# Recurrent stage of a hybrid decoder layer: two transposes interleaved by head, the key norms moved one level earlier

## The chip, the cores and the metric

The kernel runs on one NeuronCore of one Trainium2 chip. The metric is the device time of one execution in microseconds (us); the kernel before is given by the median of three executions.

## The reference

One decoder layer over 1024 tokens with 1024 channels: an RMSNorm and one combined projection; two token mixers, NSA attention and RWKV-7; a gated merge and output projection; a hierarchical mixture of experts; a final RMSNorm. The change touches only the RWKV-7 mixer. It has 8 heads of 64 channels:

```python
def rwkv7_mixer(p, mu, w0, w2, a0, a2, g2, k_k, k_a, r_k, ln_w, ln_b):
    ...
    w_log = -jax.nn.softplus(-(w0 + jnp.tanh(xw) @ w2)) - 0.5
    decay = jnp.exp(-jnp.exp(w_log.astype(f32)))
    a = jax.nn.sigmoid(a0 + xa @ a2)
    g = jax.nn.sigmoid(xg) @ g2
    kk = heads(k * k_k)
    kk = kk / jnp.maximum(jnp.linalg.norm(kk, axis=-1, keepdims=True), 1e-12)
    k = k * (1 + (a - 1) * k_a)
    ...
    def step(state, inp):
        r_t, w_t, k_t, v_t, kk_t, a_t = inp
        sa = jnp.einsum('bhvk,bhk->bhv', state, -kk_t)
        state = state * w_t[:, :, None, :] + sa[..., None] * (kk_t * a_t)[:, :, None, :] \
            + v_t[..., None] * k_t[:, :, None, :]
        return state, jnp.einsum('bhvk,bhk->bhv', state, r_t)
```

All arithmetic is float32.

## The kernel before

The program is a row of stages with a barrier between them: norm, the recurrence (`stage_recur`), projections, attention, merge, output projection, routing, experts, combination. The projection stage issues its own loads only after the recurrence has ended (its first DMA stands at 610.94 us in the timeline, the last operation of the recurrence ends at 609.42 us).

`stage_recur` handles the 8 heads as 4 pairs. A pair `p` fills the 128 partitions: head 0 in partitions 0 to 63, head 1 in 64 to 127. The 1024 tokens are 16 chunks of 64 tokens, in two lanes of 8 chunks (`x` is the lane). PSUM has 8 banks: three for each lane (`3 * x + 0, 1, 2`) and two (6 and 7) for everything that is done for the next pair `q = p + 1`. A float32 matmul of the source appears in the trace as two LDWEIGHTS and two MATMUL instructions.

Every engine runs a list that is written out by hand, and the engines meet in semaphores. For a pair the list of TensorE is:

- The turning. `turn_a`, `turn_bk` and `turn_v` transpose a, then b and k, then v of each chunk by multiplying with the identity. `turn_bk(p, x, j)` (L398) does head `j`: 8 chunks, each a stationary operand of 64 partitions by 128 columns and 64 moving columns, into bank `3 * x + j`. It is called with j = 0, then with j = 1. ScalarE copies the banks out (`tok_a` L661, `tok_bk` L666, `tok_v` L672). From the second pair on, both engines also finish the group norm of lane 1 of the pair before in this stretch: `variance(p - 1, 1)` (L538) on TensorE, and `y_roots(p - 1, 1)` on ScalarE (a logarithm L718 and an exponential L721, each behind a table load), whose results fill the places of `y_ln` and `y_root`.
- `grams` (L422): products of chunks, here head 0 and head 1 alternate, with the same stationary operand as in `turn_bk` and 128 moving columns, again into banks `3 * x + j`.
- The matrix inverse in five levels: in each, `level_x` (L457) for both lanes, a copy by ScalarE (`copy_x`, L695), `level_t` (L471, L476), and additions by VectorE. Behind each level TensorE does work for the next pair in banks 6 and 7: behind level 1 and 2 the low-rank products, behind level 3 `key_norm(q)` (L361) and the first four of the eight matmuls of `project(q, T_R, 0)` (L335), behind level 4 the other four, behind level 5 the eight of `project(q, T_R, 1)`.
- `apply_t`, `state_parts`, `own_outputs` (L510), and the chain over the 16 chunks, with the projections of v for the next pair between its steps.

The key norm of pair `q` goes so: `key_squares(q)` on ScalarE (L641) writes the squares of `kk` to `ksq_buf`, which is slot 1 of the tile `bk` (runs of 64 elements with a stride of 192); `key_norm(q)` sums them over a head; `key_max(q)` on VectorE (L873) copies the sums out of banks 6 and 7; and `key_root(q)` on ScalarE (L655, L657) takes a logarithm and an exponential of 1024 columns, each with a table load. VectorE's `delta_factors(q)` behind level 5 uses the result. In ScalarE's list `key_root(q)` stands behind level 4, after the copy of the first half of T_R (L626), and ahead of the copies of level 5; `decays(q)`, three exponentials (L645 to L647), stands behind the copies of level 3. `project(q, T_R, h)` may start once `key_max` has emptied its bank.

The last pair has no next pair, and so none of this.

## Time and profile before

| | |
|---|---|
| median of three executions | 1975.93 us (1974.32 to 1976.76) |
| the profiled execution, its own time | 1974.93 us |
| span of its trace | 1973.1 us |
| mean granted TensorE clock | 0.938 of 2.4 GHz |
| TensorE matmuls busy | 1778.9 us, 90% of the span |
| ScalarE busy | 546.2 us, 28% |
| VectorE busy | 704.7 us, 36% |
| the recurrence in the trace | about 59.8 to 609.4 us |

All times inside the program are of the profiled execution, counted from the start of the span. In a timeline row the first number is the start and the second is how long the row's instructions took from the first start to the last end; "x64" is their number, and the bracket is the idle time of the engine before them and what ended it. PE is TensorE's matmuls, PEld its weight loads, DVE VectorE, ACT ScalarE. A matmul's end is modelled, so the distance from one row's start to the next row's start tells the pace better than the second number does. A window row has its stretch, its length, the busy time and (x) the number of instructions of PE, PEld, DVE, ACT and POOL, the granted TensorE clock as a share of 2.4 GHz (PEclk), and the share and rate of the DMA engines.

### The profile page before, as it was taken

The page shows a single profiled execution, that of the slowest core. Times are in us where ns is not written, and L with a number is a line of the kernel's source. Part 1 is how long each engine was busy: PE and PEld are TensorE (multiplying, and loading weights), DVE is VectorE, ACT ScalarE, POOL GpSimd, SP SyncE. Part 2 cuts the span into 40 slices and gives each one's busy share as a digit, 9 for nine tenths or more (in the row PEclk, how much of TensorE's full clock was granted, in tenths as well). Part 3 has the DMA queues.
Part 4 walks back from the last instruction along what each step waited for, and adds up shares of the span by engine and source line. Part 5 has one row for each costly group of instructions (what it writes and reads, how often), then busy time and mean ns, then how long its engine had stood idle before and what let it go on. Part 6 is the DMA issues. An engine that isn't in the chain of part 4 may idle for free. (4 is left out here: it accounts for less than half of the span.)

```text
span 1973.1 us, 33919 instructions
## 1 busy us (share of the span) xinstructions
PE 1778.9 (90%) x14404; PEld 1219.4 (62%) x14404; DVE 704.7 (36%) x1455; ACT 546.2 (28%) x1034; POOL 194.8 (10%) x158
## 2 busy tenths in 40 slices
PE   7898998999997997899999999998994899999980
PEld 3366566666683456566666666663553788788860
DVE  2435445363442052877883111111114111111116
ACT  3324243332423011776773111100110111111112
POOL 0012011021010030000001211110000100100003
PEclk9999999999897999899999999998995899999995
DMA  7000010100003143000000110104006699999926
GB/s 299 17 33 3 1 37 2 36 2 2 3 3 112 43 106 108 23 1 2 1 1 33 54 43 32 53 0 195 32 33 273 227 358 354 364 352 356 353 105 266
DMA packets 44620, 213.00 MB, mean 108 GB/s; under 512 B 6228, under 2 KB 12756, under 8 KB 34516
## 3 DMA queue, kind: packets, MB, share of 16 engines
q1 hardware_dynamic: 32980, 169.30, 23.8%
q0 software_dynamic: 6912, 25.17, 3.5%
q10 hardware_dynamic: 4608, 16.78, 2.1%
q8 instruction: 94, 1.54, 0.3%
q14 instruction: 26, 0.21, 0.0%
HBM read 172.43 MB, written 33.03 MB: 104 GB/s over the span
## 5 line engine op out<-in xcount | busy, mean ns | idle before, releaser
L2029 PEld LDWEIGHTS ps_exp<-xT,w 128*128 128x128 f32 x2048 | 236.2, 194 | 16.2 <-issue 16.2
L2029 PE MATMUL ps_exp<-xT,w 128*128 128x128 f32 x2048 | 236.5, 277 | 1.0 <-DVE xT L2060 1.0
L335 PE MATMUL ps_recur<-hT,wr 128*128 128x512 f32 x384 | 185.9, 622 | 12.2 <-DVE bk L873 9.6
L335 PEld LDWEIGHTS ps_recur<-hT,wr 128*128 128x128 f32 x384 | 69.9, 195 | 87.4 <-issue 83.5
L1130 PE MATMUL ps_proj<-hT,wslot_p 128*128 128x512 f32 x256 | 112.0, 601 | 12.3 <-DMA wslot_p<-in_w_tiles 12.3
L1715 PE MATMUL ps_out<-wout,mT 128*128 128x512 f32 x256 | 114.2, 606 | 7.9 <-DMA wout<-in_w_out 7.9
L2037 PE MATMUL ps_exp<-w,hid_e 128*128 128x512 f32 x256 | 118.4, 605 | 2.8 <-DVE hid_e L2064 0.9
L1660 DVE TENSOR_TENSOR sg<-ps_merge,sg 128x1024 f32<-128x1024 f32 x16 | 19.6, 1225 | 228.6 <-ACT sg L1631 228.6
L1130 PEld LDWEIGHTS ps_proj<-hT,wslot_p 128*128 128x128 f32 x256 | 49.3, 193 | 75.0 <-issue 74.7
L1427 ACT ACTIVATE prob<-prob,nmin 128x640 f32<-128x640 f32 (+7 forms) x128 | 93.1, 731 | 7.3 <-DVE nmin L1482 5.9
L2064 DVE TENSOR_TENSOR hid_e<-ps_exp,sil 128x256 f32<-128x256 f32 x32 | 13.6, 425 | 221.6 <-ACT sil L2047 221.6
L1715 PEld LDWEIGHTS ps_out<-wout,mT 128*128 128x128 f32 x256 | 49.2, 194 | 68.6 <-issue 59.6
L1645 POOL TENSOR_TENSOR wg_lo<-wg,wg_hi 128x1024 fp32r<-128x1024 f32 x16 | 41.5, 2619 | 479.8 <-ACT wg_hi L1625 479.8
L1369 PE MATMUL ps_s<-qkv 64*128 64x384 f32 (+3 forms) x384 | 75.3, 497 | 14.7 <-DVE prob_c L1469 10.0
L1440 ACT ACTIVATE pt<-ps_pt 128x384 f32<-128x384 f32 (+3 forms) x192 | 75.8, 467 | 42.1 <-PE ps_pt L1381 41.8
L1381 PE MATMUL ps_pt<-ident,prob 128*128 128x128 f32 x528 | 80.4, 289 | 6.1 <-DVE prob L1508 3.7
L808 POOL TENSOR_TENSOR moff<-mt,lvl 128x512 f32<-128x512 f32 x40 | 57.8, 1463 | 283.5 <-ACT mt L682 187.1
L1631 ACT ACTIVATE sg<-ps_merge 128x1024 f32<-128x1024 f32 x16 | 16.4, 1024 | 246.1 <-PE ps_merge L1603 246.1
L1381 PEld LDWEIGHTS ps_pt<-ident,prob 128*128 128x128 f32 x528 | 58.3, 144 | 41.0 <-DVE prob L1508 22.0
L2037 PEld LDWEIGHTS ps_exp<-w,hid_e 128*128 128x128 f32 x256 | 46.0, 189 | 56.2 <-issue 45.9
L1398 PE MATMUL ps_o<-pt,vtok 128*64 128x128 f32 x1056 | 70.6, 277 | 0.0
L2047 ACT ACTIVATE sil<-ps_exp 128x256 f32<-128x256 f32 x32 | 12.3, 384 | 210.3 <-PE ps_exp L2029 210.3
(312 smaller groups left out, 2814.0 us busy)
## 6 DMA issues: line engine op xcount, KB each, us to landing
w<-in_w SPq DMA_DIRECT2D x32, 2048.0 KB, 11.1
w<-in_w SPq DMA_DIRECT2D x32, 1024.0 KB, 13.7
y_rows<-y ACTq DMA_DIRECT2D x32, 512.0 KB, 10.9
wg<-in_w_tiles SPq DMA_DIRECT2D x8, 1024.0 KB, 4.8
y_rows<-zeros_n SPq DMA_DIRECT2D x15, 512.0 KB, 14.2
wr<-in_w_tiles SPq DMA_DIRECT2D x4, 1536.0 KB, 6.9
hT<-in_xT SPq DMA_DIRECT2D x8, 512.0 KB, 7.1
wslot_p<-in_w_tiles SPq DMA_DIRECT2D x8, 512.0 KB, 3.7
```

The costliest lines, as they stand in the source:

```text
L335: ins = nc.tensor.matmul(ps[:, 6 + h, :], m.wr[:, t, k * P:(k + 1) * P], m.hT[:, k, half(h)], start=(k == 0), stop=(k == KT - 1))
L808: nc.gpsimd.tensor_tensor(moff[:, chunks(x), :], mt[:, chunks(x), :], row(lvl[:, lv, :], LANE_C), ALU.mult).then_inc(s["off"], 1)
L1130: ins = nc.tensor.matmul(ps[:, 2 * s + h, :], wslot[:, s, k * P:(k + 1) * P], m.hT[:, k, half(h)], start=(k == 0), stop=(k == KT - 1))
L1369: ins = nc.tensor.matmul(ps_s[:, j, c, 0:w], q[head(j), u.qt * P:(u.qt + 1) * P], keys[head(j), k0:k0 + w], start=True, stop=True)
L1381: ins = nc.tensor.transpose(ps_pt[:, e % PT_BANKS, b - a:b - a + P], source(u)[:, j, b:b + P], m.ident[:])
L1398: ins = nc.tensor.matmul(ps_o[head(j), 0:P], m.vtok[:, t, v0:v0 + HD], target(u)[:, j, b * P:(b + 1) * P], start=False, stop=(u.name == "w ...
L1427: nc.scalar.activation(p, p, ACT.Exp, scale=-1.0, bias=nmin[:, s, j, u.banks - 1:u.banks], accum_out=rowsum[:, s, j:j + 1]).then_inc(exp_d ...
L1440: nc.scalar.activation(target(u)[:, j, a:a + w], ps_pt[:, e % PT_BANKS, 0:w], ACT.Copy)\
L1645: nc.gpsimd.tensor_tensor(wg_lo[:, q, :], wg[:, q, :], wg_hi[:, q, :], ALU.subtract)\
L1715: ins = nc.tensor.matmul(ps[:, 2 * (t % 2) + h, :], m.mT[:, k, t * P:(t + 1) * P], wout[:, k, h * HALF:(h + 1) * HALF], start=(k == 0), st ...
L2029: ins = nc.tensor.matmul(ps[:, 2 + s, f * P:(f + 1) * P], w13[ws][:, c, f * P:(f + 1) * P], xT[s][:, c, :], start=(c == 0), stop=(c == KT ...
L2037: ins = nc.tensor.matmul(ps[:, 4 + 2 * s + h, :], hid[s][:, f * P:(f + 1) * P], w2[ws][:, f, h * HALF:(h + 1) * HALF], start=(f == 0), sto ...
```

## The change

- `turn_bk` has one call for each lane in place of two. It goes over the chunks and does head 0 and head 1 of each, as `grams` does. Its first matmul waits for both `y_out` and `y_ln`; it signals once, after both banks; the counts of `tok_done` change from four to three for each pair.
- `ksq_buf` is row 2 of the tile `mix_r` (1024 elements in a plain row; v of the pair is there at other times) in place of slot 1 of `bk`.
- `key_root(q)` stands behind `decays(q)` on ScalarE, ahead of the copies of level 4, in place of behind level 4.
- The 16 matmuls of `project(q, T_R, ...)` are spread 6, 5, 5 over levels 3, 4 and 5, in place of 4, 4, 8.

```diff
--- before.py
+++ after.py
@@ -272,7 +272,7 @@
         dcol = sb("dcol", [P, 2, NC_])
         state = sb("state", [P, NC_ + 1, CH])
         w_tok, gm, qd, rw, yt, ysq, yroot = xs, mt, moff, tinv, tinvT, mt, moff
-        spare, ksq_buf = bk[:, :, 0, :], bk[:, :, 1, :]
+        spare, ksq_buf = bk[:, :, 0, :], mix[:, 2, :]
 
         names = lambda text: [sem(n) for n in text.split()]
         const_in, wa_in, g_in = names("const_in_r wa_in g_in_r")
@@ -358,7 +358,7 @@
                 for h in range(2):
                     pe.wait_ge(lo_out, 4 * q + 2 + h + 1)
                     pe.wait_ge(ksq, 2 * q + h + 1)
-                    nc.tensor.matmul(ps[:, 6 + h, :], heads1[:], ksq_buf[:, chunks(h), :], start=True, stop=True)\
+                    nc.tensor.matmul(ps[:, 6 + h, :], heads1[:], ksq_buf[:, half(h)], start=True, stop=True)\
                       .then_inc(kn_sum, 1)
 
             def gate(p, q):
@@ -389,14 +389,16 @@
                                                m.ident[head(j), head(j)], start=True, stop=True)
                 ins.then_inc(lane[x]["tok_done"], 1)
 
-            def turn_bk(p, x, j):
-                if j == 0:
-                    pe.wait_ge(kt_set, p + 1)
+            def turn_bk(p, x):
+                pe.wait_ge(kt_set, p + 1)
                 if p > 0:
-                    pe.wait_ge(lane[x]["y_ln" if j else "y_out"], p)
+                    pe.wait_ge(lane[x]["y_out"], p)
+                    pe.wait_ge(lane[x]["y_ln"], p)
                 for i, c, o in lane_cols(x):
-                    ins = nc.tensor.matmul(ps[:, 3 * x + j, o], bk[head(j), c, j:j + 2, :].rearrange("p a t -> p (a t)"),
-                                           m.ident[head(j), head(j)], start=True, stop=True)
+                    for j in range(2):
+                        ins = nc.tensor.matmul(ps[:, 3 * x + j, o],
+                                               bk[head(j), c, j:j + 2, :].rearrange("p a t -> p (a t)"),
+                                               m.ident[head(j), head(j)], start=True, stop=True)
                 ins.then_inc(lane[x]["tok_done"], 1)
 
             def turn_v(p, x):
@@ -551,14 +553,12 @@
                 q = p + 1
                 more = q < PAIRS
                 turn_a(p, 0)
-                turn_bk(p, 0, 0)
-                turn_bk(p, 0, 1)
+                turn_bk(p, 0)
                 if p > 0:
                     variance(p - 1, 1)
                 turn_v(p, 0)
                 turn_a(p, 1)
-                turn_bk(p, 1, 0)
-                turn_bk(p, 1, 1)
+                turn_bk(p, 1)
                 turn_v(p, 1)
                 grams(p, 0, 0)
                 grams(p, 1, 0)
@@ -584,11 +584,12 @@
                         low_rank_a(q)
                     if more and lv == 3:
                         key_norm(q)
-                        project(q, T_R, 0, 0, 4)
+                        project(q, T_R, 0, 0, 6)
                     if more and lv == 4:
-                        project(q, T_R, 0, 4, KT)
+                        project(q, T_R, 0, 6, KT)
+                        project(q, T_R, 1, 0, 3)
                     if more and lv == 5:
-                        project(q, T_R, 1, 0, KT)
+                        project(q, T_R, 1, 3, KT)
                 for x in range(LANES):
                     apply_t(p, x)
                 for x in range(LANES):
@@ -638,7 +639,7 @@
             def key_squares(q):
                 act.wait_ge(kraw, q + 1)
                 for h in range(2):
-                    nc.scalar.activation(ksq_buf[:, chunks(h), :], by_chunk(kk[:, half(h)]), ACT.Square).then_inc(ksq, 1)
+                    nc.scalar.activation(ksq_buf[:, half(h)], kk[:, half(h)], ACT.Square).then_inc(ksq, 1)
 
             def decays(q):
                 act.wait_ge(lc_ready, q + 1)
@@ -657,17 +658,17 @@
                 nc.scalar.activation(spare, spare, ACT.Exp, scale=-0.5).then_inc(kn_root, 1)
 
             def tok_a(p, x):
-                act.wait_ge(lane[x]["tok_done"], 4 * p + 1)
+                act.wait_ge(lane[x]["tok_done"], 3 * p + 1)
                 nc.scalar.activation(an[:, chunks(x), 0, :], by_chunk(ps[:, 3 * x + 2, :]), ACT.Copy)\
                   .then_inc(lane[x]["tok_out"], 1)
 
             def tok_bk(p, x, j):
-                act.wait_ge(lane[x]["tok_done"], 4 * p + 2 + j)
+                act.wait_ge(lane[x]["tok_done"], 3 * p + 2)
                 nc.scalar.activation(flat(bkt[j][:, chunks(x), :]), ps[:, 3 * x + j, :], ACT.Copy)\
                   .then_inc(lane[x]["tok_out"], 1)
 
             def tok_v(p, x):
-                act.wait_ge(lane[x]["tok_done"], 4 * p + 4)
+                act.wait_ge(lane[x]["tok_done"], 3 * p + 3)
                 for j in range(2):
                     ins = nc.scalar.activation(flat(uv[j][head(1 - j), chunks(x), :]), ps[head(1 - j), 3 * x + 2, :],
                                                ACT.Copy)
@@ -773,9 +774,9 @@
                         low_rank(q, av, V_A0, 2)
                     if more and lv == 3:
                         decays(q)
+                        key_root(q)
                     if more and lv == 4:
                         copy_raw(q, T_R, 0)
-                        key_root(q)
                     if more and lv == 5:
                         copy_raw(q, T_R, 1)
                 for x in range(LANES):
```

The order of the instructions on TensorE in the turning, second pair, both lanes; the names in brackets are the semaphores waited for. Before:

```order
L398 MATMUL ps_recur<-ident,bk 128x64 [waits y_out_0,kt_set]
L398 MATMUL ps_recur<-ident,bk 128x64 x7
L398 MATMUL ps_recur<-ident,bk 128x64 [waits y_ln_0]
L398 MATMUL ps_recur<-ident,bk 128x64 x7
L538 MATMUL ps_recur<-mt,heads 128x512 [waits state_set,y_sq_1]
L407 MATMUL ps_recur<-ident,mix_r 64x64 [waits tok_out_0,w_in_n]
L407 MATMUL ps_recur<-ident,mix_r 64x64 x15
L388 MATMUL ps_recur<-ident,ar 64x64 [waits y_cent_1,factors]
L388 MATMUL ps_recur<-ident,ar 64x64 x15
L398 MATMUL ps_recur<-ident,bk 128x64 [waits y_out_1,kt_set]
L398 MATMUL ps_recur<-ident,bk 128x64 x7
L398 MATMUL ps_recur<-ident,bk 128x64 [waits y_ln_1]
```

And now:

```order
L399 MATMUL ps_recur<-ident,bk 128x64 [waits y_ln_0,y_out_0,kt_set]
L399 MATMUL ps_recur<-ident,bk 128x64 x15
L540 MATMUL ps_recur<-mt,heads 128x512 [waits state_set,y_sq_1]
L409 MATMUL ps_recur<-ident,mix_r 64x64 [waits tok_out_0,w_in_n]
L409 MATMUL ps_recur<-ident,mix_r 64x64 x15
L388 MATMUL ps_recur<-ident,ar 64x64 [waits y_cent_1,factors]
L388 MATMUL ps_recur<-ident,ar 64x64 x15
L399 MATMUL ps_recur<-ident,bk 128x64 [waits y_ln_1,y_out_1,kt_set]
L399 MATMUL ps_recur<-ident,bk 128x64 x15
```

The rows before end ahead of the last 7 of lane 1. The lane's two runs of 8 matmuls are one run of 16, and the wait for `y_ln` of the lane stands ahead of all 16; the variance of lane 1 still stands behind lane 0's.

TensorE from `key_norm` behind level 3 to the projection behind level 5 (x4 are four matmuls of the source). Before:

```order
L361 MATMUL ps_recur<-bk,heads 128x512 x2
L335 MATMUL ps_recur<-hT,wr 128x512 x4
L457 MATMUL ps_recur<-tinv,moff 64x64 x32
L471 MATMUL ps_recur<-xs,tinvT 64x64 x16
L476 MATMUL ps_recur<-tinvT,xs 64x64 x16
L471 MATMUL ps_recur<-xs,tinvT 64x64 x16
L476 MATMUL ps_recur<-tinvT,xs 64x64 x16
L335 MATMUL ps_recur<-hT,wr 128x512 x4
L457 MATMUL ps_recur<-tinv,moff 64x64 x32
L476 MATMUL ps_recur<-tinvT,xs 64x64 x32
L335 MATMUL ps_recur<-hT,wr 128x512 x8
```

And now:

```order
L361 MATMUL ps_recur<-mix_r,heads 128x512 x2
L335 MATMUL ps_recur<-hT,wr 128x512 x6
L459 MATMUL ps_recur<-tinv,moff 64x64 x32
L473 MATMUL ps_recur<-xs,tinvT 64x64 x16
L478 MATMUL ps_recur<-tinvT,xs 64x64 x16
L473 MATMUL ps_recur<-xs,tinvT 64x64 x16
L478 MATMUL ps_recur<-tinvT,xs 64x64 x16
L335 MATMUL ps_recur<-hT,wr 128x512 x5
L459 MATMUL ps_recur<-tinv,moff 64x64 x32
L478 MATMUL ps_recur<-tinvT,xs 64x64 x32
L335 MATMUL ps_recur<-hT,wr 128x512 x5
```

Four of the sixteen L335 stood behind level 3 and eight behind level 5; now six and five do. The total is the same.

ScalarE in the same stretch, from the first exponential of the decays. Before:

```order
L645 ACT_TABLE_LOAD
L645 ACTIVATE dcol<-dcol 128x16
L646 ACTIVATE raw_r<-lc 128x1024
L647 ACTIVATE tmp_r<-tmp_r 128x1024
L695 ACTIVATE xs<-ps_recur 128x512 x2
L626 ACTIVATE raw_r<-ps_recur 128x512
L655 ACT_TABLE_LOAD
L655 ACTIVATE bk<-bk 128x16x64
L657 ACT_TABLE_LOAD
L657 ACTIVATE bk<-bk 128x16x64
L695 ACTIVATE xs<-ps_recur 128x512 x2
L626 ACTIVATE raw_r<-ps_recur 128x512
```

And now (line numbers are one higher):

```order
L646 ACT_TABLE_LOAD
L646 ACTIVATE dcol<-dcol 128x16
L647 ACTIVATE raw_r<-lc 128x1024
L648 ACTIVATE tmp_r<-tmp_r 128x1024
L656 ACT_TABLE_LOAD
L656 ACTIVATE bk<-bk 128x16x64
L658 ACT_TABLE_LOAD
L658 ACTIVATE bk<-bk 128x16x64
L696 ACTIVATE xs<-ps_recur 128x512 x2
L627 ACTIVATE raw_r<-ps_recur 128x512
L696 ACTIVATE xs<-ps_recur 128x512 x2
L627 ACTIVATE raw_r<-ps_recur 128x512
```

The two table loads, the logarithm and the exponential of the key root have moved ahead of the two copies of level 4; the number of table loads is the same.

## Rows read from the trace of the kernel before

**Rows 1.** Timeline of pair 2 (p = 1), level 3 to own outputs.

```profile
306.35 1.04 ACT L647 ACTIVATE tmp_r<-tmp_r 128x1024 f32<-128x1024 f32 x1
...
309.75 1.29 DVE L873 TENSOR_SCALAR bk<-ps_recur 128x512 f32<-128x512 f32 x2
...
310.59 3.67 PE L335 MATMUL ps_recur<-hT,wr 128*128 128x512 f32 x8 [1.62 <-DVE bk L873]
...
314.19 2.08 PE L457 MATMUL ps_recur<-tinv,moff 64*64 64x64 f32 x64
...
323.57 2.08 PE L457 MATMUL ps_recur<-tinv,moff 64*64 64x64 f32 x64
...
324.29 1.28 ACT L655 ACT_TABLE_LOAD   x1
...
327.95 1.06 ACT L657 ACTIVATE bk<-bk 128x1024 f32<-128x1024 f32 x1
...
329.55 3.37 PE L476 MATMUL ps_recur<-tinvT,xs 64*64 64x64 f32 x64 [3.90 <-ACT xs L695]
...
340.89 1.23 DVE L215 TENSOR_TENSOR tmp_r<-raw_r 128x1023 f32<-128x1023 f32 x1 [1.13 <-ACT raw_r L626]
...
346.02 0.69 DVE L942 TENSOR_TENSOR mt<-ps_recur,eye 128x512 f32<-128x512 f32 x1 [1.20 <-PE ps_recur L497]
...
349.98 2.23 PE L510 MATMUL ps_recur<-mm,uv 128*64 128x64 f32 x64
```

**Rows 2.** Windows: level 4 of pair 2; then level 5's late products to apply_t, three pairs.

```profile
314.19:323.57 9.38, 9.38 (x202) 7.12 (x201) 2.77 (x4) 1.19 (x2) 2.50 (x2) 1.00 0.02 4
197.60:209.48 11.88, 11.88 (x81) 6.95 (x81) 7.40 (x7) 0.44 (x1) 0.00 (x0) 0.74 0.00 0
329.55:340.15 10.60, 10.60 (x80) 6.33 (x80) 7.40 (x7) 0.43 (x1) 0.00 (x0) 0.84 0.01 2
461.50:472.84 11.34, 11.34 (x80) 6.80 (x80) 7.40 (x7) 0.43 (x1) 0.00 (x0) 0.78 0.01 2
```

**Rows 3.** One line's instructions: L398, the turning of b and k; ns min/median/max.

```profile
L398 PE MATMUL ps_recur<-ident,bk x256: 272/272/419, 117.0 to 524.7; 64*128 64x64 f32 x128
```

**Rows 4.** Timeline of the turning of pair 2 and the products behind it.

```profile
249.30 1.01 PEld L388 LDWEIGHTS ps_recur<-ident,ar 64*64 64x64 f32 x32 [0.76 <-issue]
...
250.38 3.25 PEld L398 LDWEIGHTS ps_recur<-ident,bk 64*128 64x128 f32 x32
...
253.81 0.60 ACT L666 ACTIVATE bkt<-ps_recur 128x512 f32<-128x512 f32 x1 [0.80 <-PE ps_recur L398]
...
255.72 0.69 ACT L718 ACTIVATE moff<-ps_recur,col 128x512 f32<-128x512 f32 x1
...
256.60 3.39 PE L398 MATMUL ps_recur<-ident,bk 64*128 64x64 f32 x32
...
259.47 0.58 ACT L661 ACTIVATE an<-ps_recur 128x512 f32<-128x512 f32 x1
...
261.27 1.86 PEld L422 LDWEIGHTS ps_recur<-ar,bk 64*128 64x128 f32 x32
```

**Rows 5.** Windows: turning of b and k to the grams, four pairs; second row: pair 1's grams.

```profile
117.04:127.69 10.65, 10.65 (x165) 10.28 (x161) 1.10 (x2) 4.65 (x8) 0.00 (x0) 0.88 0.39 146
127.69:131.40 3.71, 3.71 (x34) 3.49 (x32) 1.29 (x2) 1.84 (x4) 0.00 (x0) 0.50 0.00 0
250.38:261.27 10.89, 10.68 (x166) 9.61 (x162) 3.93 (x6) 8.31 (x12) 0.00 (x0) 1.00 0.46 158
381.06:393.22 12.16, 12.16 (x166) 10.39 (x163) 3.92 (x6) 8.53 (x12) 0.00 (x0) 0.86 0.41 141
513.75:526.90 13.15, 13.15 (x166) 11.65 (x162) 3.93 (x6) 8.53 (x12) 0.00 (x0) 0.78 0.03 8
```

**Rows 6.** One line's instructions: L361 reads squares with a stride, L378 a plain row.

```profile
L361 PE MATMUL ps_recur<-bk,heads x16: 592/592/697, 79.0 to 440.3; 128*128 128x512 f32 x16
...
L378 PE MATMUL ps_recur<-tmp_r,heads x16: 592/592/970, 131.4 to 530.8; 128*128 128x512 f32 x16
```

## The prediction

> **What bounds the kernel now.** I read the windows over the recurrence first, then the timeline of one pair, then the waits. TensorE is the engine that nearly everything waits for, so the reader is to look for two things only: stretches in which TensorE stands still or runs at the lower of its two clocks, and stretches in which its instructions follow each other more slowly than they need to.
>
> The timeline of the second pair shows the first kind at level 5 [rows 1]. TensorE starts `level_x` at 323.57 and its next products only at 329.55, after 3.90 us of idleness that a copy by ScalarE (L695) ended. ScalarE was not waiting for data: from 324.29 to 329.01 it ran the key root, two table loads and two functions (4.72 us), and the copies of level 5 stood behind them in its list. Behind the stall the granted clock falls. The three windows from the late products to `apply_t` have a PEclk of 0.74, 0.84 and 0.78 [rows 2], so a part of each ran at 1.2 and not at 2.4 GHz.
>
> The second kind is the turning of b and k. 32 weight loads take 3.25 us, while the 32 of the grams, with the same form of stationary operand (64x128) and twice the moving columns, take 1.86 us [rows 4]. The one difference in form is that the grams change heads with every matmul. The windows of the turning also hold falls of the clock: 0.88, 1.00, 0.86, 0.78 in the four pairs, and 0.50 in the first pair's grams [rows 5].
>
> What is gained in the recurrence reaches the end whole, because the next stage starts its loads only when the recurrence is over. The sum is made against the profiled execution's own 1974.93 us, which is 1.0 under the median of 1975.93; the gain is then taken off the median. About 0.2% (4 us) is what a measurement of this kernel can tell from no change.
>
> **The key root one level earlier.** In the new order ScalarE comes to it when the decays end, at 306.35 + 1.04 = 307.39 [rows 1]. The first table load needs no data and is over at 308.7. The logarithm waits for the key maxima, 309.75 + 1.29 = 311.04; with 1.06 + 1.28 + 1.06 behind it the root ends at 314.5. TensorE has now 12 L335 instructions there in place of 8, and as 8 took 314.19 - 310.59 = 3.60, 12 take 5.4: level 4 starts at 316.0. ScalarE is free 1.5 us before the first product of level 4 starts, so the cover is longer than what it hides. At level 5 only a finished copy of T_R stands ahead of the copies. The stall goes in each of the three pairs that have a next one (the row reads 3.90 in all three): **11.7 us**. If a cover were gone and the root came late, TensorE would wait for it at level 4, one for one.
>
> The waits that stay: TensorE's 1.62 us for the key maxima [rows 1], which come from the same list on VectorE.
>
> **The clock behind the stall.** At full clock the three windows would last 0.74, 0.84 and 0.78 of their length: 11.88 x 0.26 + 10.60 x 0.16 + 11.34 x 0.22 = 3.1 + 1.7 + 2.5 = **7.3 us** [rows 2]. The bounds are 0 (the fall stays) and 7.3. I take all of it, since the falls lie in or right behind the stall, while level 4 of pair 2, where the same products follow each other without a gap, ran at 1.00 [rows 2]. The Trainium skill, page "TensorE: Matmul & The Clock Gate", section "What's actually happening", says that the default state is throttled and activity releases the throttle; by that rule the fall goes with the idleness, by its absence this term would be 0.
>
> **Matmuls moved from level 5.** The sum on TensorE is the same (16). But three of them, 3 x 0.90 = 2.7 us (two instructions each, 0.45 apart), no longer give VectorE time behind level 5. VectorE waited 1.13 us for T_R and 1.20 us for the first parts, 2.33 in all [rows 1]; it will be late with lane 0's parts by 0.4 us and by the part of the clock's return that lies behind level 5, 1.5 us together at most. These are first wanted at 349.98, while VectorE has them done three operations of 0.69 after 346.02, at 348.1; the lateness is absorbed there. Cost: nothing. If that were wrong, own outputs would start up to 1.5 us later than worked out, in each pair.
>
> **Turning b and k with heads alternating.** The trace does not show this form. The nearest rows on both sides: 1.01 us for 32 loads of the smaller 64x64 turn, 3.25 us as now, and the grams' 1.86 between them, whose stationary form, head order and banks are the same [rows 4]. I take 1.86, a saving of 1.39 us a lane. The Trainium skill's "TensorEngine Tiling (Array Packing)", "Theoretical Speedup", gives up to 2x for a contraction of 64; by that a lane would take 1.63, and the sum would be 1.2 us larger.
>
> In pair 1 nothing else stands in this stretch, and both lanes count: 2 x 1.39 = **2.8 us**.
>
> In pairs 2 to 4 ScalarE's list sets the end of it. Behind the second copy of b and k (253.81) it has two table loads, the logarithm, the exponential and lane 0's v before the copy that lane 1's last turn waits for (259.47) [rows 4]. Only the start of that list moves. The turning now ends at 250.38 + 1.86 = 252.24; the first copy follows 0.18 later, as the second does now, and the second 0.60 behind that, at 253.0. The gain is 253.8 - 253.0 = 0.8 us a pair, **2.4 us** for three. Lane 1's own saving of 1.39 is then spent waiting. The new wait for `y_ln` costs nothing more: the logarithm (255.72 + 0.69 = 256.41, and 0.8 earlier with the change) is ready before the 256.60 at which lane 1's turn starts today; where TensorE comes to it sooner it waits, and that wait lies under ScalarE's list. The same page, "PSUM Bottleneck", has the rule that speaks against this edit: tiling speeds up TensorE but not the emptying of PSUM. By it all four pairs would get 0.8, and the sum would be 2.0 us smaller; by the rows pair 1, without the group norm on ScalarE, gets its 2.8.
>
> **The clock in the turning.** Pair 2 takes 10.89 us from b and k to the grams at clock 1.00; pairs 3 and 4 take 12.16 and 13.15, which is 1.27 and 2.26 more; pair 1 loses 10.65 x 0.12 = 1.3 and 3.71 x 0.50 = 1.9 [rows 5]. Together 6.7 us. Pair 2 shows that the code can do without, pairs 3 and 4 run the same list and could not, and TensorE will stand still a little for ScalarE. The bounds are 0 and 6.7, and 2.3 below nothing if pair 2 gets a fall like pair 4's. I take half, **3.4 us**.
>
> **Squares in a plain row.** The sums over squares with a stride take a median of 592 ns, those over a plain row 592 ns too [rows 6]. The ScalarE instructions are the same in number and size. The row holds v, whose last readers of the pair (the v turns and the bonus) are ahead of the squares in time. Cost and gain: nothing.
>
> **The sum.** 11.7 + 7.3 + 2.8 + 2.4 + 3.4 = 27.6 us: 1947.3 against the profiled execution, **1948.3** against the median.
>
> **The rivals.**
> (a) The clock's loss stays: it falls elsewhere in the pair, and the two clock terms are 0. The gain is 11.7 + 2.8 + 2.4 = 16.9, the time 1959.0. For it: three of four turnings have a fall and not only the stalls. Against it: level 4 and the whole turning of pair 2 ran at 1.00 [rows 2, 5]. 15%.
> (b) Alternating does not speed the turning; only the key root counts: 27.6 - 8.6 = 19.0, time 1956.9. Against it: the grams. 6%.
> (c) The stall moves to level 4, because the key maxima or the root come over 1.5 us late: only the turning's 8.6 stay, time 1967.3. Against it: the margin worked out above. 4%.
> (d) The change doesn't do what it says. The lists show both moves, so this is left only for the table loads: the root stands next to the decays' exponentials, yet its own two loads are still there, and nothing is saved on ScalarE.
> (e) Slower: alternating heads in the full width of 128 columns makes each matmul wait for the one before it. Now one follows each 3.25 / 32 = 0.10 us though each lasts 0.27 us [rows 3, 4]. If all 256 followed at 0.27, they would take 256 x 0.17 = 43.5 us more, minus 19.0: 24.5 slower, time 2000.4. It decides from a distance of 0.10 + 19.0 / 256 = 0.175 us on. Against it: the grams alternate in the same form at 1.86 / 32 = 0.058 us. 2%.
>
> **How the numbers follow.** The forecast has 71%, the rivals (a), (b), (c), (e) 15, 6, 4 and 2%, and 2% is left for several small misses that end within 0.2%. The low end takes the whole of both clock terms (3.3 more) and the turn at 1.01 us (1.7 more in pair 1), and 1.6 for the spread of the runs: 1941.7. The high end takes (a) and one new fall of 2.3: 1961.3. That leaves out (c), (e) and the rest. Faster by over 0.2%: 0.94. Within: 0.03. Slower: 0.03.
>
> **What would show it.** Level 5's products wait for ScalarE less than 0.3 us; the root ends before level 4's first product starts; PEclk is 1.00 from level 5 to `apply_t`; 32 weight loads of the b and k turn take about 1.9 us; from there to the grams pair 1 takes some 7 to 8 us, pairs 2 to 4 about 10. The prediction is wrong if ScalarE's copies at level 4 come late, if the turn takes 3 us as before, or if the clock falls in new places.

## The result and the profile after

| | before | after |
|---|---|---|
| median, four executions each | 1975.75 us (1974.32 to 1976.76) | 1946.28 us (1944.19 to 1950.94) |
| ratio to before | | 0.9852 (95%: 0.9839 to 0.9866) |
| profiled execution, its own time | 1974.93 us | 1950.94 us |
| span, mean granted clock | 1973.1 us, 0.938 | 1949.1 us, 0.942 |
| recurrence: first turning to first projection matmul | 500.31 us | 473.17 us |

The kernel became 1.5% faster; the forecast was 1948.3 us. The medians lie 29.5 us apart, the two recurrences 27.1, and 27.6 had been added up. The profiled execution of after happened to be its slowest. Of the 27.1 us, 24.0 stand in the span: this execution lost 1.6 us before the first turning and 1.6 behind the recurrence, where the program is the same but for the place of the squares. From the first projection matmul to the end the profiled executions of this study take between 1354 and 1360 us, so the recurrence's own length is given with each experiment. It is not exact either: two profiles of the same kernel (e7 below) differ by 2.5 us in it, nearly all of it in the clock behind pair 4's inverse. What a change does is therefore read from the stretch that it touches.

**The stall.** The timeline of pair 2 in the kernel after, from level 3 to own outputs; it answers to [rows 1].

```profile
296.23 1.04 ACT L648 ACTIVATE tmp_r<-tmp_r 128x1024 f32<-128x1024 f32 x1
...
297.29 1.28 ACT L656 ACT_TABLE_LOAD   x1
...
299.63 1.29 DVE L874 TENSOR_SCALAR bk<-ps_recur 128x512 f32<-128x512 f32 x2
...
300.47 5.39 PE L335 MATMUL ps_recur<-hT,wr 128*128 128x512 f32 x12 [1.61 <-DVE bk L874]
300.95 1.06 ACT L656 ACTIVATE bk<-bk 128x1024 f32<-128x1024 f32 x1 [2.38 <-DVE bk L874]
...
303.32 1.06 ACT L658 ACTIVATE bk<-bk 128x1024 f32<-128x1024 f32 x1
...
305.79 2.08 PE L459 MATMUL ps_recur<-tinv,moff 64*64 64x64 f32 x64
306.98 0.60 ACT L696 ACTIVATE xs<-ps_recur 128x512 f32<-128x512 f32 x1 [2.61 <-PE ps_recur L459]
...
316.02 2.08 PE L459 MATMUL ps_recur<-tinv,moff 64*64 64x64 f32 x64
...
317.94 2.03 PE L478 MATMUL ps_recur<-tinvT,xs 64*64 64x64 f32 x64
...
326.74 1.22 DVE L215 TENSOR_TENSOR tmp_r<-raw_r 128x1023 f32<-128x1023 f32 x1
...
330.58 0.68 DVE L943 TENSOR_TENSOR mt<-ps_recur,eye 128x512 f32<-128x512 f32 x1
...
334.22 2.23 PE L512 MATMUL ps_recur<-mm,uv 128*64 128x64 f32 x64
```

The root ends at 303.32 + 1.06 = 304.38; level 4 starts 1.4 us later, and the 2.61 in the bracket of its first copy is time that ScalarE has to spare. At level 5 the late products (L478) follow with no bracket, where 3.90 us stood before. VectorE's two waits for T_R and for the first parts are gone: it is now the one that is a little behind. But L949, the last operation that own outputs need of lane 0, ends at 332.5, and L512, the own outputs, starts at 334.22 without a wait.

The windows from level 5's first product to `apply_t`, three pairs; they answer to the last three of [rows 2].

```profile
190.30:198.67 8.37, 8.37 (x140) 5.63 (x139) 4.99 (x6) 1.19 (x2) 0.00 (x0) 1.00 0.01 2
316.02:324.39 8.37, 8.37 (x139) 5.63 (x139) 4.98 (x6) 1.20 (x2) 0.00 (x0) 1.00 0.01 2
440.22:448.59 8.37, 8.37 (x140) 5.63 (x139) 4.99 (x6) 1.19 (x2) 0.00 (x0) 1.00 0.01 3
```

Those of [rows 2] begin at the late products, behind the stall; these hold the place of the stall too, and the granted clock is full in all three.

**The turning.** The weight loads of pair 1 (lane 0's b and k, then the grams), and the timeline of pair 2, which answers to [rows 4].

```profile
118.65 1.86 PEld L399 LDWEIGHTS ps_recur<-ident,bk 64*128 64x128 f32 x32
...
125.43 1.86 PEld L424 LDWEIGHTS ps_recur<-ar,bk 64*128 64x128 f32 x32
```

```profile
239.57 1.86 PEld L399 LDWEIGHTS ps_recur<-ident,bk 64*128 64x128 f32 x32
...
241.62 1.09 ACT L667 ACTIVATE bkt<-ps_recur 128x512 f32<-128x512 f32 x2 [1.33 <-PE ps_recur L399]
...
244.02 0.69 ACT L719 ACTIVATE moff<-ps_recur,col 128x512 f32<-128x512 f32 x1
...
244.85 2.00 PE L399 MATMUL ps_recur<-ident,bk 64*128 64x64 f32 x32 [0.38 <-ACT moff L719]
...
247.77 0.58 ACT L662 ACTIVATE an<-ps_recur 128x512 f32<-128x512 f32 x1
...
248.49 1.15 PE L409 MATMUL ps_recur<-ident,mix_r 64*64 64x64 f32 x32 [1.64 <-ACT an L662]
...
249.57 3.25 PEld L424 LDWEIGHTS ps_recur<-ar,bk 64*128 64x128 f32 x32
```

The b and k loads take 1.86 us where they took 3.25. In pair 2 ScalarE works without a break from 241.62 to 248.35, and TensorE stands idle for 0.38 and for 1.64 us. Right behind that the grams' loads take 3.25 us, though they took 1.86 before.

Windows of the kernel after, from b and k to the grams and then of the first lane's grams, pair by pair; columns as in [rows 5].

```profile
118.65:125.43 6.78, 6.78 (x164) 6.51 (x161) 1.10 (x2) 4.31 (x8) 0.00 (x0) 1.00 0.60 229
125.43:127.42 1.99, 1.99 (x37) 1.87 (x33) 0.80 (x2) 1.38 (x4) 0.00 (x0) 1.00 0.00 0
239.57:249.57 10.00, 7.98 (x166) 6.87 (x163) 3.93 (x6) 8.20 (x12) 0.00 (x0) 1.00 0.50 172
249.57:253.05 3.48, 3.48 (x35) 3.25 (x33) 1.29 (x2) 1.85 (x4) 0.00 (x0) 0.54 0.02 5
365.30:375.30 10.00, 7.98 (x167) 6.87 (x163) 3.92 (x6) 8.20 (x12) 0.00 (x0) 1.00 0.50 172
375.30:377.28 1.98, 1.98 (x35) 1.86 (x32) 0.79 (x2) 1.25 (x3) 0.00 (x0) 1.00 0.00 0
489.40:499.82 10.42, 8.40 (x168) 7.17 (x164) 4.01 (x6) 8.20 (x12) 0.00 (x0) 0.96 0.04 10
499.82:503.05 3.23, 3.23 (x34) 3.11 (x33) 1.12 (x2) 1.56 (x3) 0.00 (x0) 0.59 0.00 0
```

The falls of the old turning (0.88, 0.86, 0.78) are gone. But in pairs 2 and 4 the grams behind it run at little over half of the full clock; the 0.96 in pair 4's turning is the start of that same fall.

**Where the 27.1 us came from.** The starts of the first instructions of each stretch in the two traces, in us; a turning counts from its first instruction (L388) to the grams, and the next row from there to `n_times_v`, the product n times v, so that in pairs 1 to 3 it holds the projections between the grams:

| stretch | before | after | gain |
|---|---|---|---|
| turning, pairs 1 to 4 | 11.73, 11.96, 13.24, 14.23 | 7.86, 11.08, 11.08, 11.41 | 9.7 |
| grams to `n_times_v`, pairs 1 to 4 | 22.14, 20.51, 20.51, 6.91 | 20.50, 21.73, 20.50, 7.68 | -0.3 |
| level 3 to `apply_t`, pairs 1 to 3 | 40.18, 38.90, 39.65 | 33.27, 33.26, 33.27 | 18.9 |
| all else | | | -1.2 |

### The profile page after: what moved, and what is told of

It reads as the page before. It is cut to its first block and busy times, and to the rows that moved or that the text cites. A ratio compares the mean times of both kernels' runs of the same rounds, so it can differ in the third digit from the quotient of the medians.

```text
span 1949.1 us, 33919 instructions
## 1 busy us (share of the span) xinstructions
PE 1759.0 (90%) x14404; PEld 1200.1 (62%) x14404; DVE 703.9 (36%) x1455; ACT 546.4 (28%) x1034; POOL 195.2 (10%) x158
## 5 line engine op out<-in xcount | busy, mean ns | idle before, releaser
L335 PE MATMUL ps_recur<-hT,wr 128*128 128x512 f32 x384 | 184.0, 617 | 12.2 <-DVE bk L874 9.6
L335 PEld LDWEIGHTS ps_recur<-hT,wr 128*128 128x128 f32 x384 | 68.9, 192 | 86.4 <-issue 82.6
L1632 ACT ACTIVATE sg<-ps_merge 128x1024 f32<-128x1024 f32 x16 | 16.4, 1024 | 246.1 <-PE ps_merge L1604 246.1
```

Of the source, the lines that this page charges most:

```text
L335: ins = nc.tensor.matmul(ps[:, 6 + h, :], m.wr[:, t, k * P:(k + 1) * P], m.hT[:, k, half(h)], start=(k == 0), stop=(k == KT - 1))
```

## The experiments

Each is compared with runs of the kernel before on its own chip. "Recurrence" is the length in the profile, before 500.31 us, after 473.17 us. The kernel after itself was run again as the control.

**e0, the kernel after again.**

> The changed kernel itself once more, as the yardstick for the runs beside it. If its gain is the 27.7 us that the landmarks of the recurrence show in its first profile (all parts), the ratio is 0.986; the first timing gave 0.9852. A second profile also tells which falls of the clock are in the code and which are chance: by the theory that the early falls in the grams of pairs 2 and 4 are chance, they stand in other places here; by the rival that the new idle 1.6 us ahead of them causes them, they stand there again.

Measured: 1947.11 us, ratio 0.9854 (0.9838 to 0.987), recurrence 473.08 us. The falls in the grams came in all three pairs 2 to 4 this time: in pairs 2 and 4 again, and in pair 3 too. So they are no accident of one trace, as the rival in the expectation had it, but their number changes from one execution to the next. (The 27.7 us that it names are 27.1 by the table above.)

**e1, the turning alone** (the kernel before with the new `turn_bk`, its calls and counts; squares, root and spread as before).

```diff
-                turn_bk(p, 0, 0)
-                turn_bk(p, 0, 1)
+                turn_bk(p, 0)
```

> Only the turning of b and k alternates between the heads; key root, projection and squares as before. My theory: the turn takes 1.86 us for 32 loads, the 3.90 us stall at level 5 stays in three pairs with its falls of the clock; gain 8 to 9 us, ratio 0.9955. Rival (the two edits share one gain, that of the clock): more than 12 us here and less than 16 in the run with the root alone.

Measured: 1963.63 us, ratio 0.994 (0.9924 to 0.9956), recurrence 490.23 us (10.1 less), a little more than the 8 to 9 us expected. The turnings take 7.86, 11.08, 11.08 and 11.91 us. Pair 1, in which TensorE waits for nothing, runs at the full clock, and pair 4 too up to its wait of 1.64 us; the 0.83 us over 11.08 lie behind that wait. So the falls of the old turning went with the order of the heads and not with the stall. The stall is untouched; its row in pair 2, e1's timeline:

```profile
323.75 3.40 PE L478 MATMUL ps_recur<-tinvT,xs 64*64 64x64 f32 x64 [3.90 <-ACT xs L695]
```

**e2, the root alone** (the kernel before with `key_root` behind `decays` and the spread 6, 5, 5).

```diff
                         decays(q)
+                        key_root(q)
...
                         copy_raw(q, T_R, 0)
-                        key_root(q)
```

> Only the key root one level earlier and the projection spread 6, 5, 5; turning and squares as before. My theory: no wait of TensorE for ScalarE at level 5 and a PEclk of 1.00 from there to apply_t; gain 11.7 + 7.3 = 19.0 us, ratio 0.990; the turn still takes 3.25 us with its falls. Rival (the fall stays without the stall): gain 11.7, ratio 0.994.

Measured: 1954.4 us, ratio 0.9898 (0.9883 to 0.9912), recurrence 480.45 us (19.9 less). The windows from level 5's first product to `apply_t`, e2:

```profile
193.98:202.35 8.37, 8.37 (x140) 5.63 (x139) 4.98 (x6) 1.19 (x2) 0.00 (x0) 1.00 0.01 2
320.49:328.86 8.37, 8.37 (x140) 5.63 (x139) 4.98 (x6) 1.19 (x2) 0.00 (x0) 1.00 0.01 2
447.98:456.35 8.37, 8.37 (x140) 5.63 (x139) 4.99 (x6) 1.19 (x2) 0.00 (x0) 1.00 0.01 3
```

They are those of after, while the turnings keep 11.57, 12.78, 12.79 and 11.96 us. The stall and the clock behind it are one thing: the stall gone, the fall is gone, with the old turning and the old place of the squares. The two parts alone give 10.1 + 19.9 = 30.0, 2.9 more than together. Of that, 2.1 lie in the clock of the old turning: e2's four take 49.1 us, those of before, with the same instructions, 51.2. A cause for this difference is not shown.

**e3, the spread back to 4, 4, 8** (all else as after).

```diff
-                        project(q, T_R, 0, 0, 6)
+                        project(q, T_R, 0, 0, 4)
```

> The changed kernel with the sixteen T_R matmuls back at 4, 4, 8 behind levels 3, 4, 5. My theory: the work on TensorE is the same, and the root, which ends 3.9 us after the first T_R matmul, is still ahead of the first product of level 4, complete 4.8 us after it; so the time is that of the changed kernel (ratio 0.9854), and from level 3 to apply_t it takes 33.3 us again. Rival (the longer cover is what hides the root): TensorE waits at level 4, up to 0.5 us a pair, and the ratio is 0.986 or more.

Measured: 1947.68 us, ratio 0.9853 (0.9828 to 0.9877), recurrence 473.55 us. The end of the root and level 4 in pair 2, e3's timeline:

```profile
301.89 1.06 ACT L657 ACTIVATE bk<-bk 128x1024 f32<-128x1024 f32 x1
...
302.64 2.08 PE L459 MATMUL ps_recur<-tinv,moff 64*64 64x64 f32 x64
303.84 0.60 ACT L695 ACTIVATE xs<-ps_recur 128x512 f32<-128x512 f32 x1 [0.89 <-PE ps_recur L459]
```

With only eight L335 instructions as cover the root, over at 302.95, still leaves ScalarE 0.89 us to spare. The spread is not needed. From level 3 to `apply_t` it takes 33.3 us in pairs 1 and 2 as expected, and 33.9 in pair 3, where TensorE waited 2.28 us for VectorE's key maxima and not 1.62. This kernel also gives the stretch from level 5 to `apply_t` with the old work and the full clock: 10.94 us in each pair.

**e4, the squares back in `bk`.**

```diff
-        spare, ksq_buf = bk[:, :, 0, :], mix[:, 2, :]
+        spare, ksq_buf = bk[:, :, 0, :], bk[:, :, 1, :]
```

> The changed kernel with the squares back in slot 1 of bk, with a stride. My theory: same time as the changed kernel within 0.1%, key norms at 592 ns each. Rival (the stride costs something on ScalarE or TensorE that the medians hide): 0.5 us or more a pair slower, 2 us in all.

Measured: 1947.38 us, ratio 0.9857 (0.984 to 0.9873), recurrence 473.18 us. The line of the key norm's sums, first in after, then in e4:

```profile
L361 PE MATMUL ps_recur<-mix_r,heads x16: 592/592/697, 80.4 to 422.5; 128*128 128x512 f32 x16
```

```profile
L361 PE MATMUL ps_recur<-bk,heads x16: 592/592/697, 80.5 to 422.7; 128*128 128x512 f32 x16
```

A moving operand with a stride costs the same as a plain row, and ScalarE's squares take 0.62 us in both.

**e5 and e10, how fine the alternation must be** (after, with runs of two and of four chunks of one head).

```diff
-                for i, c, o in lane_cols(x):
-                    for j in range(2):
+                for j, (i, c, o) in ((j, t) for n in range(0, LANE_C, 2) for j in range(2) for t in lane_cols(x)[n:n + 2]):
```

> The changed kernel with the heads alternating after every two matmuls of the source in the turn of b and k, not after each. My theory: a weight load overlaps only the matmul of the other head, so 32 loads take between 1.86 and 3.25 us, some 2.5, and only the first pair shows it (1.3 us slower), as ScalarE sets the end in the others. Rival (the queue of TensorE takes the loads ahead whatever stands between): 1.86 us as with single alternation.

> The changed kernel with the heads alternating after every four matmuls of the source (one look, for the trace only). With runs of eight the 32 loads take 3.25 us, with runs of two 1.91. Theory A (the queue of TensorE takes loads ahead only over a few instructions): between the two, 2.4 to 3 us. Theory B (any alternation within a lane is enough): about 2.0 us.

Measured: e5 1947.38 us, ratio 0.9866 (0.9839 to 0.9893), recurrence 470.41 us; e10 one execution of 1950.19 us beside one of 1970.76 us of before, too few to compare, recurrence 474.67 us. What decides is the time of the 32 loads of a lane in pair 1, e5's and e10's weight loads:

```profile
116.44 1.91 PEld L398 LDWEIGHTS ps_recur<-ident,bk 64*128 64x128 f32 x32
```

```profile
118.77 2.47 PEld L398 LDWEIGHTS ps_recur<-ident,bk 64*128 64x128 f32 x32
```

Runs of 8, 4, 2 and 1 take 3.25, 2.47, 1.91 and 1.86 us. So it is not each change of head that saves: with runs of two there are half as many changes and the time is nearly the same. The 2.5 us expected of e5 were too much, and e10 came out as its Theory A said. The reading that fits is that loads of the other head start ahead of matmuls that still run, over a short run of one head in full and over a longer one in part; no row shows a single load doing so. The Trainium skill, page "TensorE: Matmul & The Clock Gate", section "The mechanism", says that a weight load is pulled ahead of matmuls in flight when its row group doesn't conflict; the order of the four times agrees with it. The 2.47 us also account for e10's turning of pair 1, 9.06 us: after's 7.86 and 2 x 0.61.

One thing is not separated: in this turn the PSUM bank changes with the head. The turns of a and v alternate heads within one bank and take 1.01 us for 32 loads of half the columns, so a change of bank is not needed there; for b and k no run has the one without the other.

**e6, the exponential of the group norm later.** In pairs 2 to 4 ScalarE does the exponential (with its table load) behind the copies of v of lane 0 and a of lane 1, in place of ahead of both.

```diff
-                    y_roots(p - 1, 1)
+                    y_roots(p - 1, 1, late=True)
                 tok_v(p, 0)
                 tok_a(p, 1)
+                if p > 0:
+                    y_exp(p - 1, 1)
```

> The changed kernel, but in pairs 2 to 4 the exponential of the group norm of the pair before, with its table load (1.91 us), stands on ScalarE behind lane 0's v and lane 1's a and no longer ahead of them. My theory (ScalarE's list sets the end of the turning): TensorE's idle 1.64 us ahead of lane 1's v goes, the turning takes 9.4 us in place of 11.1; a part of the 1.6 us is given back because VectorE's norm then comes 1.7 us later ahead of the masks; gain 0.3 to 1.5 us a pair and, if the idle time caused the falls of the clock in the grams, up to 1.2 more in two of them: ratio 0.982 to 0.985. Rival (VectorE was the bound there all along): turning shorter, but the products behind it longer by the same, ratio 0.9854.

Measured: 1944.09 us, ratio 0.9849 (0.9827 to 0.9872), recurrence 469.78 us. Two lines of e6's timeline in pair 2:

```profile
246.48 1.15 PE L409 MATMUL ps_recur<-ident,mix_r 64*64 64x64 f32 x32
...
253.94 2.38 PE L335 MATMUL ps_recur<-hT,wr 128*128 128x512 f32 x5 [1.70 <-DVE bonus L918]
```

The last turn waits for nothing, the turning takes 9.37 us in place of 11.08, and the grams run at the full clock in all pairs; pair 2's window:

```profile
247.56:250.25 2.69, 2.25 (x36) 1.97 (x32) 2.07 (x4) 2.64 (x5) 0.00 (x0) 1.00 0.03 6
```

But they stand still for 0.44 us, and then TensorE waits 1.70 us for VectorE's bonus, which needs the later exponential's result: from the grams to `n_times_v` it takes 22.46 us, where 20.50 is the time at the full clock. Against after the three turnings gain 5.5 us and the stretches behind them give 3.1 back: most of the gain is handed to the next engine. The ratio can't be told from the control's 0.9854.

**e9, the idle time filled.** In pairs 2 to 4 lane 1's turn of b and k is done twice, the second time over the first. This changes nothing but that TensorE works where it stood idle.

```diff
-                for i, c, o in lane_cols(x):
+                for i, c, o in lane_cols(x) * (2 if x == 1 and p > 0 else 1):
```

> The changed kernel, but in pairs 2 to 4 lane 1's turn of b and k is done twice over with the same result, so that TensorE computes in the 1.64 us in which it waited for ScalarE; nothing else is moved. My theory (that idle time brings the falls of the clock in the grams): the turning takes 11.1 to 11.4 us as before, but no window of the grams has a PEclk under 0.9 and from grams to the product n times v it is 20.5 us in pairs 2 and 3; the time is 0 to 3 us less. Rival (it is the whole turning, with its 64 columns for each load, that brings the fall): the grams stay at 0.5 to 0.6 in some pairs, the time is that of the changed kernel or up to 1 us more.

Measured: 1946.11 us, ratio 0.9851 (0.9831 to 0.9871), recurrence 467.43 us. Windows of the turning and the grams, pairs 2 and 4:

```profile
237.97:249.12 11.15, 10.77 (x228) 9.64 (x227) 4.93 (x8) 8.64 (x13) 0.00 (x0) 1.00 0.44 156
249.12:251.10 1.98, 1.98 (x36) 1.86 (x32) 0.79 (x2) 1.36 (x4) 0.00 (x0) 1.00 0.00 0
...
486.41:497.56 11.15, 10.77 (x227) 9.63 (x226) 4.93 (x8) 8.64 (x13) 0.00 (x0) 1.00 0.04 10
497.56:499.55 1.99, 1.99 (x37) 1.87 (x33) 0.79 (x2) 1.37 (x4) 0.00 (x0) 1.00 0.00 0
```

With 1.8 us of matmuls more in each pair the turning is 0.07 us longer, and the grams are 1.98 us in all. So the falls in the grams come from TensorE's idleness before them. Over all profiles: with 1.64 us of idleness ahead of lane 1's last turn (eight profiles, three pairs each; 1.62 in e5) the grams fell in 20 of 24, with e10's 1.07 us in 3 of 3, and without it (e6, e8, e9) in 0 of 9. The recurrence is 5.7 us shorter than after's, of which 2.4 lie between the grams and `n_times_v`; most of the rest is the clock later in pair 4. The median shows no gain that the runs can tell from the control's.

**e7, the key maxima first** (run twice). What is left to wait for at level 3 is VectorE, which changes the keys (L867, L868) ahead of the maxima (L874). The two change places; the change of keys uses slot 1 of `bk` as scratch.

```diff
-                        change_key(q)
                         key_max(q)
+                        change_key(q)
```

> The changed kernel with VectorE's key maxima ahead of the change of the keys, whose scratch is slot 1 of bk, free now that the squares are elsewhere. My theory: the 1.61 us that TensorE waits for the maxima at level 3 go in three pairs, and some 2 of the 4.70 in the first pair's opening: gain 6.9 us, ratio 0.982. Rival (the change of the keys, 2 us later, makes VectorE late for level 4): a new wait of up to 2 us at level 4, ratio 0.9854.

> The key maxima first, once more, as the yardstick for the run with both edits: ratio 0.983, and by both theories the same profile: 13.1 us from level 3 to level 4.

Measured: 1941.41 us, ratio 0.983 (0.9806 to 0.9855), and 1939.52 us, ratio 0.9826 (0.9807 to 0.9846); recurrence 467.11 and 469.57 us. In e7's timeline the key norm of pair 3 and the projection behind it:

```profile
291.31 1.99 PE L361 MATMUL ps_recur<-mix_r,heads 128*128 128x512 f32 x4
...
293.31 1.95 PE L335 MATMUL ps_recur<-hT,wr 128*128 128x512 f32 x4
```

The wait of 1.61 us is gone in three pairs, and at the program's opening 4.70 us became 2.65: 3 x 1.6 + 2.05 = 6.9 us. No new wait at level 4 comes of it, as the rival had it. The ratios lie 4.7 and 5.5 us under the control's and both intervals overlap with it, so the gain is shown by the profile and not by the totals alone.

Part of it is lost again. In both profiles all three turnings of pairs 2 to 4 are longer than 11.08 us (11.90, 11.56, 11.90 in e7), and all three grams fell: 3.7 us more than in after. The windows of pair 2 up to the wait of 1.64 us, and from there to the grams:

```profile
232.26:240.62 8.36, 7.97 (x163) 6.83 (x162) 2.48 (x5) 6.19 (x9) 0.00 (x0) 1.00 0.58 206
240.62:244.16 3.54, 1.90 (x32) 1.81 (x33) 2.45 (x4) 2.45 (x5) 0.00 (x0) 0.59 0.02 5
```

These are falls like those in after's grams, begun sooner: the clock is full up to the wait.

**e8, e6 and e7 together.**

> The changed kernel with both edits: the exponential of the group norm behind lane 0's v and lane 1's a, and the key maxima ahead of the change of the keys. My theory: the gains add, 6.9 us of the maxima and some 2 to 4 us of the turning, as the falls of the clock in the grams stay away; ratio 0.981. Rival (VectorE, late in both, takes one back): as with the maxima alone, 0.983.

Measured: 1936.83 us (1933.48 to 1940.6), ratio 0.9813 (0.9791 to 0.9835), recurrence 463.09 us. This is the fastest version, about 9 us under the kernel after, and its interval lies below after's 0.9839. Against e7 alone (0.9826, 0.9807 to 0.9846) the intervals overlap, so e6's part of it is not shown by the total, only by the profile: no fall in any turning or gram of pairs 1 to 4. Both 0.981 and the rival's 0.983 lie within the interval.

## Why the prediction held, and where it did not

- **The stall, 11.7 us: right.** The order of events is the predicted one: root over before level 4, no wait at level 5. The margin is 1.4 us where 1.5 was worked out.
- **The clock behind it, 7.3 us: right.** With e3's 10.94 us as the stretch at full clock, before's three of 17.86, 16.58 and 17.32 hold 51.76 - 32.82 = 18.9 us, of which 11.7 are idle and 7.2 clock. e2, and e3 with the old spread, show that the stall brought it. The Trainium skill, page "TensorE: Matmul & The Clock Gate", section "What's actually happening", says that throttled is the default and activity releases it; at level 5 the trace agrees (1.00 in all three pairs). In the old turning the clock fell though TensorE was idle for 0.2 us at most, so idleness is not the only thing that lowers it here.
- **Moved matmuls and VectorE, nothing: right.** Own outputs start without a wait. That the spread was needed was not claimed, and e3 shows that it is not.
- **The turning in pair 1, 2.8 us: right** (1.86 us for a lane, as the grams' row said). From b and k to the grams it took 6.78 us, a little under the 7 to 8 that the prediction named, because 1.1 us of clock came back with it.
- **The turning in pairs 2 to 4, 2.4 us: right in mechanism, 0.2 short.** 11.96 to 11.08 is 0.88 us a pair, set by ScalarE. ScalarE's list there is mostly the group norm, with the copies behind it. The Trainium skill's rule on emptying PSUM, page "TensorEngine Tiling (Array Packing)", section "PSUM Bottleneck", agrees with these pairs, where lane 1's last turn waited 1.64 us for a copy, and not with pair 1, which got its 2.8 us, as the rows had said.
- **The clock in the turning, 3.4 us: the sum came near, the step was wrong.** The prediction took half of one loss of 6.7 us. In fact two things happened. The falls in the old turning went: 9.7 - 2.8 - 2.6 = 4.3 us, and 1.6 in pair 1's grams. And new falls came behind the wait of 1.64 us: they cost 1.2 and 0.8 us in the grams of pairs 2 and 4 (and the 0.3 by which pair 4's turning passes 11.08, already in the 4.3), with 1.2 more lost in small pieces elsewhere. That is 4.3 + 1.6 - 2.0 - 1.2 = 2.7 us net. That this lies near 3.4 is luck, as the prediction's working holds neither the full return nor the new falls. The prediction had written that TensorE "will stand still a little for ScalarE" and allowed 2.3 us for a fall in pair 2 only as a bound; it had worked out the longer wait and not asked what the clock would do behind it. By its own test, "if the clock falls in new places", this step missed.
- **Squares in a plain row, nothing: right** (e4).
- The rivals: (a) fell with e2 and with the windows at 1.00, (b) with the 1.86 us, (c) with the copy of level 4 that ScalarE is early for, (e) with the same 1.86 us. The table loads of (d) are indeed still there: one stands at 297.29 in the timeline of after.

## What to carry to other kernels

Put a long piece of work of a helping engine at a place where the main engine has more independent work of its own queued than the piece takes, and check the next place where the helper's copies are wanted. When a matmul stream on half of the rows is slow, alternate the halves; runs of two were enough here, runs of four were not. And price a wait with the clock behind it: a saving that only turns into idleness of TensorE can cost more than it was, as in the grams here, and then the helper's list is the place to work.

## What the hardware showed unexpectedly

- Idleness of 1.64 us among small matmuls is enough for a fall (20 of 24 cases; 0 of 9 where it was filled or taken away): 32 grams' loads then take 2.8 to 3.5 us in place of 1.86. In e10 1.07 us was enough, with 2.4 to 2.5 us. The same length in another place is not: the wait of 1.6 us for the key maxima at level 3, between matmuls on all 128 rows, brought no fall in 33 cases (three pairs in each of the eleven profiles that have it; once it was 2.28 us). After's pair 2 behind that wait:

```profile
300.47:305.79 5.32, 5.32 (x13) 2.17 (x13) 0.45 (x1) 3.40 (x3) 0.00 (x0) 1.00 0.00 0
```

- Weight loads go faster when the two halves of the rows alternate in short runs: 32 take 3.25, 2.47, 1.91, 1.86 us for runs of 8, 4, 2, 1 chunks (two loads each).
- What made the clock fall in the old turning stays open. TensorE was idle there for 0.2 us or less [rows 5], and three of four fell in before and in e2. With the heads in runs of four or fewer (twelve profiles) pair 1 never fell, and in pairs 2 to 4 no turning fell ahead of its wait for ScalarE. That it goes with the order of the heads is shown (e1 against e2), the cause is not.
- A table load doesn't wait for what its function waits for. In after one starts at 297.29, right behind the exponential of the decays, while the logarithm behind it waits until 300.95 for VectorE. Of the root's four steps only three lie behind the maxima.
